# Linear-attention solve in a hybrid decoder: Z summed in PSUM by TensorE, casts divided by head between ScalarE and VectorE, group norm and A moved

### Which function is being tuned?

```python
def _wkv_step(S, inp):
    r, w, k, v, kk, a = inp
    sa = jnp.einsum('bhvk,bhk->bhv', S, kk)
    S = (S * w[:, :, None, :] - sa[..., None] * (kk * a)[:, :, None, :]
         + v[..., None] * k[:, :, None, :])
    o = jnp.einsum('bhvk,bhk->bhv', S, r)
    return S, o
...
    kk = k * k_k.reshape(RWKV_HEADS, RWKV_HEAD)
    kk = kk * lax.rsqrt(jnp.sum(kk * kk, axis=-1, keepdims=True) + 1e-12)
...
    s_final, o = lax.scan(_wkv_step, wkv_state.astype(jnp.float32), seq)
    o = jnp.moveaxis(o, 0, 1)
    mean = jnp.mean(o, axis=-1, keepdims=True)
    var = jnp.mean(jnp.square(o - mean), axis=-1, keepdims=True)
    o = ((o - mean) * lax.rsqrt(var + GN_EPS) * ln_g.reshape(RWKV_HEADS, RWKV_HEAD)
         + ln_b.reshape(RWKV_HEADS, RWKV_HEAD))
    o = o + jnp.sum(r * k * r_k, axis=-1, keepdims=True) * v
```

### Which lines change?

Z is no longer added by VectorE: TensorE multiplies Z with an identity (i64b) into the same PSUM region and so adds it there, and all that a stage leaves is cast once, head 0 by ScalarE and head 1 by VectorE (xyz_part says which columns). Masks and WT change sign to fit. The group norm's mean is subtracted by a matmul that is added to O in PSUM; ScalarE makes the casts, squares and copies that VectorE and GpSimd made. A is made by GpSimd from kf, which ScalarE writes.

```diff
+    for off in (C_M4, C_M4S):
+        for q in (0, 128):
+            c[:, off + q:off + q + 64] *= -1.0
...
+def xyz_part(K, SH, h, k, nG, NK):
+
+    dst = K.XZY[:, 2 * h:2 * h + nG, :]
+    src = SH[h][:, 0:192 * nG].rearrange("p (a t) -> p a t", t=192)
+    if k == 0:
+        cut = lambda a: a.rearrange("p a (q t) -> p a q t", t=64)[:, :, 0:3:2, :]
+    else:
+        z0, z1 = 0 if k < NK - 2 else 64, 128 if k == NK - 1 else 192
+        cut = lambda a: a[:, :, z0:z1]
+    return cut(dst), cut(src)
...
-        E.wait_ge(S["dve_pr"], (g, "A"))
         E.wait_ge(S["pool_pr"], (g, "K"))
         E.wait_ge(S["pool_pr"], (g, "R"))
+        E.wait_ge(S["pool_pr"], (g, "A"))
...
                 if k == 0:
                     E.wait_ge(S["act_sc"], (g, "y", h))
                 else:
-                    E.wait_ge(S["act_sc"], (g, "xy", k - 1, h))
+                    E.wait_ge(S[("act_sc", "dve_sc")[h]], (g, "xy", k - 1, h))
                     if k == 1:
                         E.wait_ge(S["pool_sc"], (g, "z1", h))
-                    else:
-                        E.wait_ge(S["dve_sc"], (g, "z", k - 1, h))
                 for G in range(nG):
                     for x in range(2):
                         q, o = 2 * h + G, SH[h][HS(x), G * 192:G * 192 + 192]
                         Y = K.XZY[HS(x), q, 128:192]
                         if k == 0:
                             mm(o[:, 0:64], Y, X)
-                        elif k < NK - 2:
-                            mm(o[:, 0:128], Y, K.XZY[HS(x), q, 0:128])
                         else:
-                            ins = mm(o[:, 64:128], Y, K.XZY[HS(x), q, 64:128])
+                            z0 = 0 if k < NK - 2 else 64
+                            E.mm_open(o[:, z0:128], Y, K.XZY[HS(x), q, z0:128], True, False)
+                            ins = E.mm_open(o[:, 64:128], K.i64b[HS(x), :], K.XZY[HS(x), q, 64:128], False, True)
                         if k < NK - 1:
                             ins = mm(o[:, 128:192], X, Y)
...
-                E.wait_ge(S["dve_po"], (g - 1, "c"))
+                E.wait_ge(S["act_po"], (g - 1, "m2"))
...
-        yield 4.3
+        yield 3.17
+        E.wait_ge(S["act_po"], (g, "ob"))
+        E.mm_open(O[:, 0:n], K.blkb[:], K.ob[:, 0:n], False, True).then_inc(S["pe_po"].up((g, "mean")), 1)
+        yield stage_at(3) + 0.96
         E.wait_ge(S["act_po"], (g, "o2"))
-        E.wait_ge(S["pool_po"], (g, "ob"))
-        mm(O[:, 0:n], K.blkb[:], K.ob[:, 0:n])
-        mm(O[:, 256:256 + n], K.blkb[:], K.o2[:, 0:n]).then_inc(S["pe_po"].up((g, "mv")), 1)
+        E.wait_ge(S["act_po"], (g, "ot"))
+        mm(O[:, 256:256 + n], K.blkb[:], K.o2[:, 0:n]).then_inc(S["pe_po"].up((g, "var")), 1)
...
+        yield 5.75
+        if g >= 1:
+            E.wait_ge(S["pool_pr"], (g - 1, "A"))
+            E.wait_ge(S["dve_pr"], (g - 1, "T"))
+        act(K.kf[:, N], K.k[:, N], AF.Copy, scale=K.vcol(V_KK, j)).then_inc(up((g, "kf")), 1)
...
-        yield 2.95
-        E.wait_ge(S["dve_po"], (g, "ot"))
+        yield 2.1
+        E.wait_ge(S["pe_sc"], (g, "O", 3))
         if g >= 1:
-            E.wait_ge(S["pe_po"], (g - 1, "mv"))
-        act(K.o2[:, N], K.ot[g % 2][:, N], AF.Square).then_inc(up((g, "o2")), 1)
-        yield 5.3
-        E.wait_ge(S["pe_po"], (g, "mv"))
+            E.wait_ge(S["pe_po"], (g - 1, "mean"))
+        act(K.ob[:, N], O[:, N], AF.Copy, scale=-1.0 / 64).then_inc(up((g, "ob")), 1)
+        yield 4.32
+        E.wait_ge(S["pe_po"], (g, "mean"))
+        if g >= 1:
+            E.wait_ge(S["pe_po"], (g - 1, "var"))
+        act(K.o2[:, N], O[:, N], AF.Square).then_inc(up((g, "o2")), 1)
+        yield 6.82
+        if g >= 2:
+            E.wait_ge(S["dve_po"], (g - 2, "e"))
+            E.wait_ge(S["pool_po"], (g - 2, "y"))
+        cpa(K.ot[g % 2][:, N], O[:, N]).then_inc(up((g, "ot")), 1)
+        yield 8.7
+        E.wait_ge(S["pe_po"], (g, "var"))
         if g >= 1:
             E.wait_ge(S["dve_po"], (g - 1, "d"))
-        act(K.m2[:, N], O[:, N], AF.Square, scale=1.0 / 64).then_inc(up((g, "m2")), 1)
+        cpa(K.m2[:, N], O[:, 256:256 + n]).then_inc(up((g, "m2")), 1)
         yield 12.52
-        E.wait_ge(S["dve_po"], (g, "var"))
-        act(K.m2[:, N], K.m2[:, N], AF.Ln, bias=GN_EPS).then_inc(up((g, "ln")), 1)
+        E.wait_ge(S["act_po"], (g, "m2"))
+        act(K.m2[:, N], K.m2[:, N], AF.Ln, bias=GN_EPS, scale=1.0 / 64).then_inc(up((g, "ln")), 1)
...
-        for k in range(NK - 1):
-            for h in range(2):
-                yield stage_at(k) + 0.3 + 0.6 * h
-                E.wait_ge(S["pe_sc"], (g, "x", k, h))
-                dst = K.XZY[:, 2 * h:2 * h + nG, :].rearrange("p a (q t) -> p a q t", t=64)
-                src = SH[h][:, 0:192 * nG].rearrange("p (a q t) -> p a q t", q=3, t=64)
-                if k < NK - 2:
-                    dst, src = dst[:, :, 0:3:2, :], src[:, :, 0:3:2, :]
-                else:
-                    dst, src = dst[:, :, 2, :], src[:, :, 2, :]
-                cpa(dst, src).then_inc(up((g, "xy", k, h)), 1)
+        for k in range(NK):
+            yield stage_at(k) + 0.3
+            E.wait_ge(S["pe_sc"], (g, "x", k, 0))
+            dst, src = xyz_part(K, SH, 0, k, nG, NK)
+            cpa(dst, src).then_inc(up((g, "xy", k, 0)), 1)
+            if k == NK - 1:
+                break
...
-            cpa(K.WT[:, 0:nG, x, :], SH[x][:, 0:64 * nG].rearrange("p (a t) -> p a t", t=64)).then_inc(up((g, "wt", x)), 1)
+            act(K.WT[:, 0:nG, x, :], SH[x][:, 0:64 * nG].rearrange("p (a t) -> p a t", t=64), AF.Copy, scale=-1.0).then_inc(up((g, "wt", x)), 1)
...
-        yield 14.55
+        yield 15.72
         if g >= 2:
             E.wait_ge(S["pe_sc"], (g - 2, "O", 3))
-        if u.sample:
-            ex, b3 = K.EBs[:, :, 0:8], NT
-        else:
-            ex, b3 = K.EB[:, :, 0:128], 128
-        f3 = lambda z: z.rearrange("p (b t) -> p b t", t=b3)
-        E.wait_ge(S["act_pr"], (g, "E"))
-        stt(f3(K.AR[u.par][:, 0, N]), f3(K.k[:, N]), K.nkk[:, j:j + 1], ex, ALU.mult, ALU.mult).then_inc(up((g, "A")), 1)
-        yield 15.72
         E.wait_ge(S["act_pr"], (g, "ta"))
+        E.wait_ge(S["act_pr"], (g, "kf"))
         E.wait_ge(S["pool_pr"], (g, "t7"))
         if g >= 1:
             E.wait_ge(S["dve_pr"], (g - 1, "B"))
-        stt(K.ta[:, N], K.ta[:, N], 1.0, K.k[:, N], ALU.add, ALU.mult).then_inc(up((g, "T")), 1)
+        stt(K.ta[:, N], K.ta[:, N], 1.0, K.kf[:, N], ALU.add, ALU.mult).then_inc(up((g, "T")), 1)
         yield 15.74
         E.wait_ge(S["act_pr"], (g, "Ei"))
         E.wait_ge(S["dve_pr"], (g, "T"))
-        stt(K.BTt[u.par][:, N], K.ta[:, N], vcol(V_KK, j), K.s[:, N], ALU.mult, ALU.mult).then_inc(up((g, "B")), 1)
+        tt(K.BTt[u.par][:, N], K.ta[:, N], K.s[:, N], ALU.mult).then_inc(up((g, "B")), 1)
 
     def scan(u):
         g, par, j, nG, NK = u.g, u.par, u.j, u.n // 128, 3 if u.sample else 6
                     ALU.mult, ALU.mult)
             tt(K.SBK[:, h, 0:nG, 64:256], SH[h][:, 0:256 * nG].rearrange("p (g t) -> p g t", t=256)[:, :, 64:256],
                m4[:, 64:256].unsqueeze(1).to_broadcast([128, nG, 192]), ALU.mult).then_inc(up((g, "sk", h)), 1)
-        for k in range(1, NK):
-            for h in range(2):
-                yield stage_at(k) + 0.75 + 0.6 * h
-                Z = K.XZY[:, 2 * h:2 * h + nG, 64:128]
-                E.wait_ge(S["pe_sc"], (g, "x", k, h))
-                if k < NK - 1:
-                    E.wait_ge(S["act_sc"], (g, "xy", k, h))
-                if k == 1:
-                    E.wait_ge(S["pool_sc"], (g, "z1", h))
-                tt(Z, SH[h][:, 0:192 * nG].rearrange("p (a t) -> p a t", t=192)[:, :, 64:128], Z, ALU.add).then_inc(up((g, "z", k, h)), 1)
+        for k in range(NK):
+            yield stage_at(k) + 0.9
+            E.wait_ge(S["pe_sc"], (g, "x", k, 1))
+            if k == 0:
+                E.wait_ge(S["act_sc"], (g, "y", 1))
+            dst, src = xyz_part(K, SH, 1, k, nG, NK)
+            cp(dst, src).then_inc(up((g, "xy", k, 1)), 1)
...
-        yield 2.35
-        E.wait_ge(S["pe_sc"], (g, "O", 3))
-        if g >= 2:
-            E.wait_ge(S["dve_po"], (g - 2, "e"))
-            E.wait_ge(S["pool_po"], (g - 2, "y"))
-        cp(K.ot[g % 2][:, N], O[:, N]).then_inc(up((g, "ot")), 1)
-        yield 6.05
-        E.wait_ge(S["act_po"], (g, "m2"))
-        stt(K.m2[:, N], O[:, 256:256 + n], 1.0 / 64, K.m2[:, N], ALU.mult, ALU.subtract).then_inc(up((g, "var")), 1)
-        yield 7.3
-        stt(K.ot[g % 2][:, N], O[:, N], -1.0 / 64, K.ot[g % 2][:, N], ALU.mult, ALU.add).then_inc(up((g, "c")), 1)
...
+        yield 7.6
+        ex = K.EBs[:, :, 0:8] if u.sample else K.EB[:, :, 0:128]
+        E.wait_ge(S["act_pr"], (g, "kf"))
+        tt(f3(K.AR[u.par][:, 0, N]), f3(K.kf[:, N]), ex, ALU.mult).then_inc(up((g, "A")), 1)
...
-        yield 2.6
-        E.wait_ge(S["dve_po"], (g, "ot"))
-        if g >= 1:
-            E.wait_ge(S["pe_po"], (g - 1, "mv"))
```

(43 more changed lines are left out.)

### What does the profiler show before the change?

One profiled execution on the slowest core, in us unless ns is written; L12 is line 12 of the kernel. 1 busy time (PEld: TensorE's weight loads), 2 busy tenths in 40 slices (PEclk: granted clock), 3 DMA queues, 4 the chain that ended last, 5 costly groups with the idle time before them and its releaser, 6 DMA issues.

```text
span 2266.5 us, 57009 instructions; the slowest of 8 cores (2258.3 to 2266.5 us)
## 1 busy us (share of the span) xinstructions
PE 1827.8 (81%) x21771; PEld 1078.0 (48%) x21771; DVE 1440.0 (64%) x3967; ACT 1225.3 (54%) x3103; POOL 864.1 (38%) x1755
## 2 busy tenths in 40 slices
PE   2886877678988897789888888788888898778886
PEld 1454444565544454445444454444444555445544
DVE  2564666555767676567676676665666776666655
ACT  2454555576555565556645655555545466545551
POOL 1342344443434443334343432343434343344431
PEclk9998899778999998899999998988989899989998
DMA  7368434895645447535443738444634455655473
GB/s 167 57 97 159 65 60 77 148 150 101 102 87 91 85 69 164 74 64 102 76 86 72 134 72 156 72 76 75 110 62 74 99 85 94 103 91 79 76 109 96
DMA packets 100036, 216.20 MB, mean 95 GB/s; under 512 B 43161, under 2 KB 45362, under 8 KB 99734
## 3 DMA queue, kind: packets, MB, share of 16 engines
q0 software_dynamic: 50336, 168.05, 46.2%
q1 hardware_dynamic: 49430, 44.49, 7.7%
HBM read 364.69 MB, written 15.86 MB: 168 GB/s over the span
## 4 chain that ended last, share of the span: by engine, by line
PE 51%; DVE 18%; ACT 12%; issue 11%; DMA 5%; POOL 4%; DVEq 0%; SPq 0%; ACTq 0%; POOLq 0%
PE ps L189 43%; PE ps L192 4%; PE ps L195 4%; DVE s_dense L215 3%; ACT L198 2%; DVE s_Mst L215 2%; ACT s_XZY L201 2%; ACT s_dense L198 2%; DVE s_M L215 1%; DVE s_ot L215 1%; ACT s_R L198 1%; DVE s_U L212 1%; DMA s_dense<-rdd 1%; DVE s_XZY L212 1%; DVE s_AR L215 1%
## 5 line engine op out<-in xcount | busy, mean ns | idle before, releaser
L189 PE MATMUL ps<-s_xnT,s_ring 128*128 128x256 bf16 (+1 forms) x4384 | 924.0, 350 | 35.3 <-DVE s_dense L215 20.5
L189 PEld LDWEIGHTS ps<-s_xnT,s_ring 128*128 128x128 bf16 x4384 | 401.4, 103 | 259.4 <-issue 60.8
L231 POOL DMA_DIRECT2D s_ring<-wall x288 | 167.6, 583 | 573.2 <-PE ps L189 554.9
L201 ACT CAST s_XZY<-ps 128x256 bf16<-128x256 f32 (+2 forms) x816 | 255.9, 335 | 226.8 <-PE ps L189 225.0
L212 DVE TENSOR_TENSOR s_XZY<-ps,s_XZY 128x128 bf16<-128x128 f32 (+1 forms) x672 | 174.8, 284 | 135.7 <-ACT s_XZY L201 106.6
L189 PE MATMUL ps<-s_XZY 64*64 64x64 bf16 (+1 forms) x4704 | 186.6, 211 | 65.6 <-DVE s_XZY L212 41.7
L198 ACT ACT_TABLE_LOAD x147 | 188.6, 1283 | 83.0 <-PE ps L189 53.9
L189 PEld LDWEIGHTS ps<-s_XZY 64*64 64x64 bf16 x4704 | 131.5, 112 | 194.9 <-DVE s_XZY L212 143.6
L198 ACT ACTIVATE s_dense<-ps 128x512 f32<-128x512 f32 (+3 forms) x208 | 116.4, 565 | 139.9 <-PE ps L189 123.2
L215 DVE SCALAR_TENSOR_TENSOR s_dense<-s_dense,ps 128x512 f32<-128x512 f32 (+1 forms) x168 | 109.9, 654 | 108.0 <-ACT s_dense L198 76.2
L212 DVE TENSOR_TENSOR s_U<-ps,s_kn 64x128 bf16<-64x128 f32 x256 | 73.8, 288 | 123.9 <-PE ps L192 120.9
(11 more groups left out here) (263 smaller groups left out, 4105.1 us busy)
## 6 DMA issues: line engine op xcount, KB each, us to landing
s_ring<-wall POOLq DMA_DIRECT2D x288, 512.0 KB, 6.3
s_xt<-xall SPq DMA_DIRECT2D x34, 512.0 KB, 9.9
y<-s_xt SPq DMA_DIRECT2D x17, 512.0 KB, 4.7
s_R<-ck POOLq DMA_DIRECT2D x16, 512.0 KB, 8.8
s_R<-cv POOLq DMA_DIRECT2D x8, 512.0 KB, 8.8
s_dense<-cv POOLq DMA_DIRECT2D x8, 512.0 KB, 9.4
s_dense<-rdd SPq DMA_DIRECT2D x16, 256.0 KB, 7.0
s_R<-swkv SPq DMA_DIRECT2D x16, 256.0 KB, 6.1
```

The source lines that it names most:

```text
L189: return self.put(self.e.matmul(out, lhsT, rhs, start=start, stop=stop))
L201: return self.put(self.e.copy(out=out, in_=in_))
L231: return self.e.dma_start(out=out, in_=in_)
```

### How fast was the old version?

| what | value |
|---|---|
| time, median of 3 (lowest to highest) | 2267.76 us (2267.12 to 2275.86) |
| the profiled execution's own time | 2267.66 us |
| its span, slowest core (all cores) | 2266.5 us (2258.3 to 2266.5) |
| busy PE / PEld | 1827.8 us (81%) / 1078.0 us (48%) |
| busy DVE / ACT / POOL | 1440.0 us (64%) / 1225.3 us (54%) / 864.1 us (38%) |
| chain that ended last | PE 51%, DVE 18%, ACT 12%, issue 11%, DMA 5%, POOL 4% |
| granted TensorE clock, mean of a core | 0.925 to 0.931 |

### Faster or slower?

Run time went up by 1.0%.

The change makes the kernel slower: 2293.15 us (median of 4, 2290.79 to 2294.0) against 2268.34 us of the kernel before on the same chip, ratio 1.0103 with a 95% interval of 1.0082 to 1.0123. Medians here are over all executions of a kernel; the ratios leave out executions in which one die ran at a disturbed clock.

The account below looks back on a forecast made before the run. The prediction took the solve's latency to bind where the change acts. Gains of 64 us (solve, net of added matmuls), 10 (ob) and 10 (M), less 34 for ScalarE queueing, gave 50 us less: 2218 us, range 2178 to 2264.

Parts of the forecast that it names:

- That the latency of the solve's casts and adds binds TensorE: Solve stages: the loader's 194.9 us idle, 143.6 until VectorE's add, means latency binds; net gain 64 us.
- That both heads would be back 0.4 us sooner: Each of five solve stages: both heads back about 0.6 us after the products, where casts and adds took 0.98 us.
- That the 8 added matmuls cost 0.20 us a stage, 64 us in all: TensorE in the solve: 8 more weight loads and matmuls a stage cost 0.20 us, over 5 stages and 64 units.
- That the group norm's wait for ob would mostly go: Group norm: the 17 us wait for GpSimd's ob should mostly go, counted as 10 us gained.
- That VectorE's relief would shorten the state chain's waits for M by 10 us: State chain: VectorE losing A and three group-norm passes may shorten the 52 us wait for M updates, counted as 10 us.
- That ScalarE's longer queue would cost 34 us: ScalarE: a longer group-norm relay, with kf, ob and ot among head 0's casts, delays stages; 34 us taken off the gain.
- The way to the other side: Solve: queueing keeps gaps, added TensorE work (64 us) stays, half uncovered gives 2300 us; slower by over 0.5%: chance 0.10.

### Why was the prediction wrong?

The forecast was 2218 us, a gain of 50; measured were 2293 us, a loss of 25. Two causes make up the distance. The gain never came: the solve's part of the change, forecast to save 64 us, cost 0.65 us in each prompt unit, just what the group norm's and A's part gained there (0.63 us). And the loss has one main cause: in the 8 sample units the last cast of head 0 was put on ScalarE behind 2.45 us of mask products, TensorE idled and its clock fell. Those units took 20.2 us more on the average core, 19.7 of them time lost to the lower clock, which is nearly all of the excess of the mean span (20.8 us). With that one cast made by VectorE the kernel took 2277.8 us in place of 2293.2, with 1.8 us of excess left in them; the mean span of the cores was then that of the kernel before (2260.6 and 2260.1 us), and the 8 us that remain are in a wider spread of the cores.

- **That the latency of the solve's casts and adds binds TensorE: this step failed.** It rested on 194.9 us in which the weight loader was idle ahead of the solve's loads, 143.6 of them until VectorE's add. Such idle time had been called the better sign that TensorE waits for data; it is not. TensorE's matmuls themselves waited only 43.8 us for those adds. The loader runs ahead of the matmuls: in one stage it had its six dense weights in within 0.55 us, while the matmuls stream 4 x 256 and 2 x 512 = 2048 columns. In a long run of 256-column matmuls 20 loads took 2.29 us, 0.114 us each; by that the columns take 0.92 us (an estimate), and the next stage started 0.97 us after the first dense load in the kernel before, 0.98 us with the casts divided and the adds left out. The dense group of that stage, from the groups by form in this stretch of the kernel before:

```profile
L189 PE MATMUL ps<-s_xnT,s_ring 128*128 128x256 bf16 x4 | 0.6, 275 | 0.0
L189 PE MATMUL ps<-s_xnT,s_ring 128*128 128x512 bf16 x2 | 0.6, 379 | 0.0
```

  This agrees with the Trainium skill, TensorE: Matmul & The Clock Gate, "Step-by-step: what each phase is for", by which TensorE takes weight loads ahead of matmuls that are still in flight. The adds of the kernel before were back at 604.59, just ahead of a start at 604.64 that the dense work set anyway. With the casts divided between the engines, no addition of Z and TensorE's work as before, the kernel took 2296.6 us: 25 us slower, not faster. In its full-clock prompt units the shorter latency was worth 0.28 us, most of it in one stage, where the forecast had 0.4 us in each of five.
- **That both heads would be back 0.4 us sooner: over-sized.** The casts of both heads spanned 0.73 us (595.76 to 596.49) where casts and adds had taken 0.98 us, so 0.25 us. The forecast also left out that head 1's first cast would stand on VectorE behind the pass for r: that stage grew by 0.35 us a unit, more than the shorter latency gave back. How the kernel does with that cast ahead of the pass is untested.
- **That the 8 added matmuls cost 0.20 us a stage, 64 us in all: the sign was right, the size double.** Added to the kernel before they cost 29 us (1.0127), 0.38 us a unit, 0.08 us a stage; with divided casts 0.10 us a stage.
- **That the group norm's wait for ob would mostly go: right.** It fell from 17.3 to 3.2 us, 14 us where 10 were counted.
- **That VectorE's relief would shorten the state chain's waits for M by 10 us: wrong place, and more of it.** They stayed at 52 us. The chain's wait for U fell from 35 to 20 us. With the group norm's and A's part alone the kernel took 2239.4 us, 29 us less. That VectorE's lost passes are what freed U is argued, not shown.
- **That ScalarE's longer queue would cost 34 us: not where it was looked for.** The relay of the group norm cost nothing that the 29 us gain leaves visible. The one place found where ScalarE's order hurt was the sample unit's last cast, which the prediction did not look at: it costed a prompt unit 64 times and no sample unit.
- **The way to the other side** that was named, gaps filled by queueing on ScalarE and VectorE with half of TensorE's added work uncovered, 2300 us, came near in time, by luck. It missed the mechanism: the loader's gaps were in the main filled by dense matmuls that it had run ahead of, and the clock was not in it.

In sum, for a prompt unit at full clock: the divided casts +0.15, the matmuls +0.50, the norm's part -0.63 us; +0.02 by this sum, -0.01 measured. The forecast had -1.0 us for the first two together (64 us over 64 units).

What stays open: how far a unit's clock falls after a given idle stretch differed between cores and kernels. With the casts divided and no addition of Z, the sample units took 7.2 us more than before, though their cast was already on VectorE; their time lost to the clock grew by 8.6 us, and no run here says why.

### What carries over to other kernels?

Idle time of the weight loader is not idle time of TensorE: lay the matmul columns between two waits against the time between them, and cut latency only where the waits of the matmuls themselves name it (43.8 us here, not 143.6). Where a loop already covers most of its latency with dense work, moving an add onto TensorE costs more than it gains. Before a cast is given to another engine, look at what already stands in that engine's order at that place. When a pass moves to another engine, go through every kind of unit that runs it, the rare ones too: the same cast that is harmless in 64 units stood behind 2.45 us of other work in 8, and the time was lost at the lower clock that followed the gap.

### What did the runs show of the hardware?

- The clock multiplied a small wait. In the sample unit shown, TensorE was busy for 1.70 of 4 us, its longest idle stretch there was 2.2 us, and the granted clock was then at 0.50 for more than 8 us, though in 8 of them TensorE was busy for 7.81. That the clock follows TensorE's activity is what the Trainium skill says in TensorE: Matmul & The Clock Gate, "What's actually happening"; the traces agree, with 19.7 us lost to it in 8 units on the average core.
- Groups of 64 x 64 tiles alternate with groups of 128 x 128 here, twice in a stage. The Trainium skill, TensorEngine Tiling (Array Packing), "Tiling Modes", says that a change of tiling mode drains TensorE. No run here sets such a drain apart. By the estimate above, 0.92 us of columns within 0.97 us, 0.05 us is left for it in the dense stretch of one stage; by the 0.110 us that lie between the starts of those 256-column matmuls it is 0.09 us.
